# Inverting the 16x16 diagonal blocks of a triangular system on GpSimd instead of on the matrix engine

## The chip, the cores and the metric

The kernel runs on one core of one Trainium2 chip. The metric is the device time of one execution in microseconds. Three runs of the kernel before took 2997.2, 2997.67 and 3002.77 us; the median is 2997.67 us. The profiled execution took 2996.64 us, of which the span on the engines is 2994.9 us.

## The reference

One inference step of a two-layer decoder trunk: 16 meta tokens and 256 prompt tokens of one sequence, and 4 tokens of each of 8 running sequences, with a model width of 2048. Layer 0 mixes tokens by causal pooling, layer 1 by RWKV-7 time mixing; after each comes a gated MLP of width 5504 with a causal convolution of width 3. The part that matters here is the state update of the RWKV layer, for each of 32 heads of width 64:

```python
def step(S, inp):
    r_t, w_t, k_t, v_t, a_t, b_t = inp
    sa = jnp.einsum('bhvk,bhk->bhv', S, a_t)
    S = S * w_t[:, :, None, :] + sa[..., None] * b_t[:, :, None, :] + v_t[..., None] * k_t[:, :, None, :]
    y = jnp.einsum('bhvk,bhk->bhv', S, r_t)
    return S, y
```

Because `sa` of a token depends on the `sa` of every earlier token, a chunk of 64 tokens is handled as a unit lower triangular system of 64 unknowns, whose inverse is applied to all rows at once.

## The kernel before

**The stages.** Activations lie transposed, features on partitions and 304 tokens along the free dimension. The large products (pooling, the MLPs, and the projections k, v, r, o of the RWKV layer) stream their weights from HBM: each group of weights comes in four parts into `RAW`, ScalarE and VectorE split it into a high and a low half, and TensorE makes three passes. Between the projection r and the projection o lies the RWKV stage. It handles the heads in 16 pairs, two heads of 64 rows on the 128 partitions, with the tokens in 5 chunks of 64 (4 of the prompt and a tail that holds the last 16 prompt tokens and the 32 tokens of the running sequences).

**The software pipeline.** `pipeline` calls `iteration(t, ...)` on every engine. In iteration t an engine works on four pairs at once: `operands` prepares pair n = t + 1 (norms, decays, the block-diagonal tiles `BD`, their transposes, and the Gram products), `inverse` inverts the triangles of pair t, `chain` runs the chunk-by-chunk recurrence of pair j = t - 1, and `finish` applies the group norm of pair t - 2. There are 18 iterations, from -1 to 16. Twelve of them run in a hardware loop of six passes with two iterations each; the others are written out. Pair t's inverse is taken in iterations 0 to 15.

**The inverse before.** At the end of iteration t - 1 VectorE masks the Gram products into `LT` (128 x 5 chunks x 128, the strictly triangular part of two heads) and adds the identity (L1320). `XT` = `LT` times the level-0 mask (L1321) is the inverse of all 2x2 blocks. TensorE transposes it (L804), ScalarE copies the transpose to `XM` (L1000). Then come five levels, s_ = 0 to 4, which merge blocks of 2 into 4, 4 into 8, 8 into 16, 16 into 32 and 32 into 64. In each level TensorE multiplies `LT` with `XM` (L661), VectorE masks the product into `T1` (L1248), TensorE makes the new `XM` and `XT` (L672, L673), and ScalarE (chunks 0 and 1, and the tail) and VectorE (chunks 2 and 3: L1276, L1277) copy them from PSUM. The tail chunk takes part in levels 0 to 2 only, as its blocks need no more than 16 rows. The five levels are interleaved with the five chunks of the chain: level s_ and chunk s_ stand in the same pass of the loop `for s_ in range(LV)`.

**The order of the work.** Each engine executes its own program in order; a semaphore wait stops everything behind it on the same engine. TensorE's order in a pass of the loop is: the first products of the level (`t1_products`), `rows_product` of the chain, the transpose of its right-hand side, `update_products`, `sa_product`, `state_products`. After the five passes it transposes the tiles of pair t + 1, makes the group-norm sums and the last state of the chain, and then the Gram products from which VectorE makes the next `LT`. GpSimd copies v into `BD[2]`, then (finish) makes two products over 304 tokens (L1571, L1573), then spreads the last rows of the chain over nine state columns (L1551, twice two), and scales the outgoing states (L1592, L1595).

**The queue of SP.** In this stage one pass of `pair_io` serves a pair: it waits for the outgoing state (`fin_ready`, signalled behind L1595), stores it (L508), loads the second-layer weights of a later pair (L511), waits for the store, and loads the initial states of the next pair (L514). SP waits 604.8 us in all for `fin_ready`. `RAW` holds the first group of the projection o, loaded ahead of the stage; it is already split, and the space is not used again until the stage is over.

Of the kernel before, what the change touches and what calls it, by code (L numbers as in the profile page):

```python
# [32 lines left out]
TOK = PROMPT + NSEQ * TSAMPLE  # L33
# [24 lines left out]
RSTEPS = 10  # L58
# [111 lines left out]
def build(nc, W_all, L2_all, xT, params, ffnpar, consts, pool_st, shift_st, wkv_st, conv_st,  # L170
          yT, pool_out, shift_out, wkv_out, conv_out, x_spill):
# [13 lines left out]

    RAW = [sb(f"raw{q}", [128, 8 * 128]) for q in range(4)]
# [60 lines left out]
    XT = [sb(f"xt{i}", [128, CHUNKS, 128], at=at_hh) for i in range(2)]  # L247
# [4 lines left out]

    DEC, NKK, PIN, TA, TB, TC, KP, PPT = [
# [8 lines left out]
    XM = sb("xm", [128, CHUNKS, 128], at=at_h)  # L262
    T1 = sb("t1", [128, CHUNKS, 128], at=at_h)
# [55 lines left out]
    xset_ready = [sem(f"xset_ready{z}") for z in range(2)]  # L319

    LV = 5
    TAIL_LV = 3
# [111 lines left out]
    with nc.Block() as block:  # L434
# [3 lines left out]
        def _(sp):  # L438
# [65 lines left out]

            def pair_io(p, i, weights=True, states=True):
# [13 lines left out]
            pair_io(PAIRS - 3, 1)  # L519
            pair_io(PAIRS - 2, 0, weights=False)  # L520
# [16 lines left out]
        def _(pe):  # L537
# [106 lines left out]
            def iteration(t, par, operands=True, inverse=True, chain=True, finish=True):  # L644
# [3 lines left out]
                def t1_products(l, z):  # L648

                    cs = [2 * z, 2 * z + 1]  # L650
# [5 lines left out]
                    if z and l < TAIL_LV:  # L656
                        cs.append(CHUNKS - 1)
                        if l:
                            pe.wait_ge(xtail_ready, TAIL_LV * t + l)
                    for i, c in enumerate(cs):  # L660
                        mm = mm_(bank[2 + z][:, cols(i)], LT[:, c, :], XM[:, c, :], start=True, stop=True)  # L661
                    mm.then_inc(t1_mm, 1)

                def update_products(l, z):

                    cs = [2 * z, 2 * z + 1] if z < 2 else [CHUNKS - 1]
                    if z == 2 and l == 0:
                        pe.wait_ge(bonus_ready, t + 1)
                    pe.wait_ge(t1_ready, 2 * LV * t + 2 * l + min(z, 1) + 1)
                    for i, c in enumerate(cs):  # L670
# [1034 lines left out]
```

## Time and profile before

| | busy us | share of the span | instructions |
|---|---|---|---|
| profiled execution | 2996.64 | | |
| span | 2994.9 | | 58656 |
| TensorE matmul | 2810.5 | 94% | 20120 |
| TensorE weight load | 2716.6 | 91% | 20120 |
| VectorE | 1818.0 | 61% | 2889 |
| ScalarE | 1397.9 | 47% | 2477 |
| GpSimd | 478.2 | 16% | 851 |

The page cuts the span into 40 equal slices of 74.9 us each and shows the busy share of each engine in tenths. The RWKV stage lies from about 1349 to 2025 us, slices 18 to 27; the stretches before and after are the streamed products. A row of a group of instructions has the line of the kernel, the engine, the operation, the tiles written and read, the shapes, and then the sum of busy time and the mean of one instruction. A row of the timeline has its start, its duration, and the idle time before it in brackets.

### The profile page before, as it was taken

How to read it: one execution, taken by the hardware profiler on the slowest of the kernel's cores; microseconds unless marked ns; L12 is line 12 of the kernel's file. 1: busy time of each engine (PE TensorE's matmuls, PEld its weight loads, DVE VectorE, ACT ScalarE, POOL GpSimd, SP SyncE). 2: the span in 40 equal slices, each digit the busy share in tenths (PEclk: the TensorE clock that was granted, in tenths of full speed). 3: DMA queues.
4: the chain of work that ended last, by engine and by line, in shares of the span. 5: the costliest groups of instructions: out<-in, count | busy, mean ns of one | idle time of the engine just before them, and what ended most of it. 6: DMA issues, size and time to landing. Idle time of an engine off the chain costs nothing.

```text
span 2994.9 us, 58656 instructions
## 1 busy us (share of the span) xinstructions
PE 2810.5 (94%) x20120; PEld 2716.6 (91%) x20120; DVE 1818.0 (61%) x2889; ACT 1397.9 (47%) x2477; POOL 478.2 (16%) x851
## 2 busy tenths in 40 slices
PE   3899999999999699997999999979899999999997
PEld 2799999999999699996888888869899999999997
DVE  7656546554554875337888877844566546654554
ACT  1577435543453454334444444423477535543552
POOL 4212001110113100000222222212122001110112
PEclk7899999999999899999999999979999999999999
DMA  3555444444444444440000000005355544455444
GB/s 121 158 160 160 157 160 154 154 161 156 159 141 164 148 151 159 159 150 18 30 29 29 22 21 29 30 23 192 138 168 162 167 163 160 160 169 167 162 142 146
DMA packets 113650, 381.81 MB, mean 127 GB/s; under 512 B 12080, under 2 KB 22960, under 8 KB 113328
## 3 DMA queue, kind: packets, MB, share of 16 engines
q1 hardware_dynamic: 113584, 380.95, 38.7%
q8 instruction: 39, 0.64, 0.1%
q14 instruction: 27, 0.22, 0.0%
HBM read 368.30 MB, written 12.60 MB: 127 GB/s over the span
## 4 chain that ended last, share of the span: by engine, by line
PE 89%; DVE 6%; ACT 2%; issue 2%; POOL 0%; DMA 0%; DVEq 0%; ACTq 0%; POOLq 0%
PE bank L540 24%; PE bank L542 24%; PE bank L541 24%; PE bank L673 2%; PE bank L672 2%; PE bank L661 2%; PE bank L618 1%; PE bank L696 1%; PE bank L706 1%; DVE pext L1362 1%; PE bank L787 1%; ACT L975 1%; PE bank L777 1%; PE bank L778 1%; PE bank L711 1%
## 5 line engine op out<-in xcount | busy, mean ns | idle before, releaser
L1103 DVE TENSOR_TENSOR wlo<-raw,whi 128x1024 fp32r<-128x1024 f32 (+1 forms) x672 | 793.3, 1195 | 776.7 <-ACT whi L826 776.1
L540 PE MATMUL bank<-h_hi,whi 128*128 128x290 f32 (+1 forms) x3520 | 1059.7, 301 | 46.6 <-DVE h_lo L1129 39.4
L826 ACT ACTIVATE whi<-raw 128x1024 fp32r<-128x1024 f32 (+1 forms) x672 | 686.1, 1033 | 835.6 <-PE bank L542 814.5
L542 PE MATMUL bank<-h_hi,wlo 128*128 128x290 f32 (+1 forms) x3520 | 1057.4, 300 | 0.0
L541 PE MATMUL bank<-h_lo,whi 128*128 128x290 f32 (+1 forms) x3520 | 1056.4, 300 | 0.0
L540 PEld LDWEIGHTS bank<-h_hi,whi 128*128 128x128 f32 x3520 | 668.6, 190 | 50.7 <-issue 45.1
L541 PEld LDWEIGHTS bank<-h_lo,whi 128*128 128x128 f32 x3520 | 669.1, 190 | 0.0
L542 PEld LDWEIGHTS bank<-h_hi,wlo 128*128 128x128 f32 x3520 | 668.9, 190 | 0.0
L540 PE MATMUL bank<-act_hi,whi 128*128 128x304 f32 (+1 forms) x1376 | 410.1, 298 | 1.1 <-DVE act_lo L1188 1.1
L542 PE MATMUL bank<-act_hi,wlo 128*128 128x304 f32 (+1 forms) x1376 | 410.4, 298 | 0.0
L541 PE MATMUL bank<-act_lo,whi 128*128 128x304 f32 (+1 forms) x1376 | 409.7, 298 | 0.0
L1501 POOL COPY ulast<-uext 128x2 f32 x172 | 142.2, 827 | 1354.6 <-ACT uext L873 1354.6
L540 PEld LDWEIGHTS bank<-act_hi,whi 128*128 128x128 f32 x1376 | 258.6, 188 | 1.6 <-DVE act_lo L1188 1.6
L541 PEld LDWEIGHTS bank<-act_lo,whi 128*128 128x128 f32 x1376 | 258.8, 188 | 0.0
L542 PEld LDWEIGHTS bank<-act_hi,wlo 128*128 128x128 f32 x1376 | 258.6, 188 | 0.0
L1176 DVE SCALAR_TENSOR_TENSOR conv<-uext,fpar,conv 128x320 f32<-128x320 f32 (+1 forms) x344 | 187.5, 545 | 67.0 <-ACT conv L884 36.2
L673 PE MATMUL bank<-xt,t 128*128 128x128 f32 x736 | 142.7, 285 | 0.1
L884 ACT ACTIVATE conv<-uext,fpar 128x320 f32<-128x320 f32 (+1 forms) x172 | 112.2, 652 | 56.9 <-ACT uext L873 56.9
L661 PE MATMUL bank<-xm,lt 128*128 128x128 f32 x736 | 113.6, 286 | 12.0 <-ACT xm L1000 8.9
L672 PE MATMUL bank<-t,xt 128*128 128x128 f32 x608 | 118.0, 276 | 0.0
L673 PEld LDWEIGHTS bank<-xt,t 128*128 128x128 f32 x736 | 114.7, 201 | 0.3 <-DVE t L1248 0.3
L661 PEld LDWEIGHTS bank<-xm,lt 128*128 128x128 f32 x736 | 94.6, 193 | 16.6 <-ACT xm L1000 9.3
(223 smaller groups left out, 3413.1 us busy)
## 6 DMA issues: line engine op xcount, KB each, us to landing
raw<-W_all SPq DMA_DIRECT2D x648, 512.0 KB, 3.3
s0bd<-wkv_st SPq DMA_DIRECT2D x16, 512.0 KB, 3.5
raw<-W_all SPq DMA_DIRECT2D x32, 192.0 KB, 3.2
wkv_out<-sout SPq DMA_DIRECT2D x16, 288.0 KB, 2.1
l<-L_all SPq DMA_DIRECT2D x16, 256.0 KB, 2.6
x<-xT SPq DMA_DIRECT2D x4, 608.0 KB, 5.8
x_spill<-x SPq DMA_DIRECT2D x1, 2432.0 KB, 7.2
x<-x_spill SPq DMA_DIRECT2D x1, 2432.0 KB, 8.8
```

The costliest lines, as they stand in the source:

```text
L540: mm_(acc, wh, xh, start=first, stop=False)
L541: mm_(acc, wh, xl, start=False, stop=False)
L542: return mm_(acc, wl, xh, start=False, stop=last)
L618: mm = mm_(bank[2 * q + i][:, 0:TOK], RAW[q][:, w], pdiff_all[:, k, :], start=c == 0, stop=c == 3)
L661: mm = mm_(bank[2 + z][:, cols(i)], LT[:, c, :], XM[:, c, :], start=True, stop=True)
L672: mm_(bank[4 + z][:, cols(i)], XT[par][:, c, :], T1[:, c, :], start=True, stop=True)
L673: mm = mm_(bank[4 + z][:, cols(2 + i)], T1[:, c, :], XT[par][:, c, :], start=True, stop=True)
L826: activation(WHI[q][:, 0:n], RAW[q][:, 0:n], ACT.Copy).then_inc(whi_ready, 1)
L884: activation(conv[i][:, 0:w], uext[i][:, 0:w], ACT.Identity, bias=fpar[:, ds(col), 3], scale=fpar[:, ds(col), 0])\
L1103: tt(WLO[q][:, 0:n], RAW[q][:, 0:n], WHI[q][:, 0:n].bitcast(f32), ALU.subtract).then_inc(wlo_ready, 1)
L1176: ins = stt(conv[i][:, 0:w], uext[i][:, tap:tap + w], fpar[:, ds(col), tap], conv[i][:, 0:w], ALU.mult, ALU.add)
L1501: nc.gpsimd.tensor_copy(ulast[:, ds(col), 0:2], uext[i][:, p:p + 2].rearrange("p (o b) -> p o b", o=1))
```

## The change

The first three levels, which make the inverse of every 16x16 block on the diagonal, are taken from TensorE, VectorE and ScalarE. There are 8 such blocks per chunk (two heads of four), 40 per pair. Eight DMAs write the blocks from `LT` to `lane_in` in DRAM, one more brings them into `LN`, one block to a partition, 40 partitions of 256 numbers. GpSimd inverts them in place by substitution: 14 steps of two instructions, a product of a column with a row into `LP` and an addition, each instruction waiting for the one before it. One more instruction writes the transposed blocks to `LNT`. Two DMAs store both to `lane_out`, and 16 DMAs bring them to the diagonal of `XMS` (four chunks) and `XS` (five chunks), the seeds. TensorE keeps the merges of levels 3 and 4, which start from the seeds; the tail chunk is used as it comes out of the substitution. All 27 DMAs of a pair are issued by SP.

```diff
-RSTEPS = 10
+RSTEPS = 9
+B16 = 16
+LANES = 8 * 5
+LSTEPS = 2 * (B16 - 2)
...
+    at_raw = list(top)
+    XMS = sb("xmseed", [128, CHUNKS - 1, 128], at=at_raw)
+    LN, LNT = [sb(n, [LANES, B16, B16], at=at_raw) for n in ("lane", "lane_t")]
+    LP = sb("lane_p", [LANES, 64], at=at_raw)
...
+    XS = [sb(f"xseed{i}", [128, CHUNKS, 128], at=at_x) for i in range(2)]
...
     LV = 5
-    TAIL_LV = 3
+    L0, NL = 3, 2
...
+            def block_of(t, hb):
+                return t[B16 * hb:B16 * hb + B16, :, B16 * hb:B16 * hb + B16]
+
+            def lanes_in(t):
+
+                sp.wait_ge(lt_ready, t + 1)
+                for hb in range(8):
+                    sp.dma_start(lane_in[:, hb].rearrange("c s t -> s c t"), block_of(LT, hb)).then_inc(gathered, 16)
+                sp.wait_ge(gathered, 128 * (t + 1))
+                sp.dma_start(LN, lane_in.rearrange("c h s t -> (c h) s t")).then_inc(lane_loaded, 16)
+
+            def lanes_out(t, i):
+
+                sp.wait_ge(lane_done, t + 1)
+                for z, src in enumerate((LN, LNT)):
+                    sp.dma_start(lane_out[z].rearrange("c h s t -> (c h) s t"), src).then_inc(lane_stored, 16)
+                sp.wait_ge(lane_stored, 32 * (t + 1))
+                for hb in range(8):
+                    sp.dma_start(block_of(XMS, hb), lane_out[1, 0:CHUNKS - 1, hb].rearrange("c s t -> s c t")).then_inc(seeds_loaded, 16)
+                    sp.dma_start(block_of(XS[i], hb), lane_out[0, :, hb].rearrange("c s t -> s c t")).then_inc(seeds_loaded, 16)
...
+            def pair(t, i, **of):
+                lanes_in(t)
+                pair_io(t - 1, 1 - i, **of)
+                lanes_out(t, i)
+
+            lanes_in(0)
+            lanes_out(0, 0)
+            lanes_in(1)
+            lanes_out(1, 1)
             with sp.Fori(0, PAIRS // 2 - 2) as g:
-                pair_io(2 * g + 1, 1)
-                pair_io(2 * g + 2, 0)
...
+                pair(2 * g + 2, 0)
+                pair(2 * g + 3, 1)
...
                 def t1_products(l, z):
-                    if l:
-                        pe.wait_ge(xset_ready[z], LV * t + l)
-                    else:
+                    if l > L0:
+                        pe.wait_ge(xset_ready[z], NL * t + (l - L0))
+                    elif z == 0:
                         pe.wait_ge(grams_left, t + 1)
-                        pe.wait_ge(x2_ready, 2 * t + z + 1)
+                        pe.wait_ge(seeds_loaded, 256 * (t + 1))
...
                 for s_ in range(LV):
-                    if inverse:
-                        t1_products(s_, 0)
-                        if s_ == 0:
-                            t1_products(s_, 1)
                     if chain:
                         rows_product(s_)
-                    if inverse and s_:
+                    if inverse and s_ >= L0:
+                        t1_products(s_, 0)
                         t1_products(s_, 1)
...
                     pe.wait_ge(rkk_ready, n + 1)
+                    if later(n):
+                        pe.wait_ge(bonus_ready, n)
...
-                    pe.wait_ge(xt2_ready, n + 1)
-                    for c in range(CHUNKS):
-                        mm = TRANSPOSE(bank[5][:, cols(c)] if c < 4 else bank[7][:, TOK:TOK + 128], XT[m][:, c, :], ident)
-                    mm.then_inc(x2_mm, 1)
...
-                    if inverse and s_ < TAIL_LV:
-                        act.wait_ge(xtail_mm, TAIL_LV * t + s_ + 1)
-                        x_evac(6, (CHUNKS - 1,), xtail_ready)
+                    if inverse and s_ >= L0:
+                        act.wait_ge(xup_mm, 2 * NL * t + 2 * (s_ - L0) + 2)
+                        x_evac(5, (2, 3), xset_ready[1])
...
-                    link(tt(LT, LT, ident.rearrange("p (o w) -> p o w", o=1).broadcast_to([128, CHUNKS, 128]), ALU.add))
-                    tt(XT[m], LT, lev(0, CHUNKS), ALU.mult).then_inc(xt2_ready, 1)
+                    tt(LT, LT, ident.rearrange("p (o w) -> p o w", o=1).broadcast_to([128, CHUNKS, 128]), ALU.add).then_inc(lt_ready, 1)
...
             pool.wait_ge(unit_used, end("r"))
+            pool.wait_ge(wlo_ready, 4 * G["o"] + 4)
+            nc.gpsimd.memset(XMS, 0.0)
...
+                if inverse:
+                    pool.wait_ge(lane_loaded, 16 * (t + 1))
+                    for u in range(1, B16 - 1):
+                        shape = [LANES, u, B16 - 1 - u]
+                        part = LP[:, 0:shape[1] * shape[2]].rearrange("l (s t) -> l s t", s=u)
+                        rest = LN[:, 0:u, u + 1:B16]
+                        pool_link(nc.gpsimd.tensor_tensor(part, LN[:, 0:u, u:u + 1].broadcast_to(shape),
+                                                          LN[:, u:u + 1, u + 1:B16].broadcast_to(shape), ALU.mult))
+                        pool_link(nc.gpsimd.tensor_tensor(rest, rest, part, ALU.add))
+                    one = ones[0:LANES, 0:B16].rearrange("l (o t) -> l o t", o=1).broadcast_to([LANES, B16, B16])
+                    nc.gpsimd.tensor_tensor(LNT, LN.rearrange("l s t -> l t s"), one, ALU.mult).then_inc(lane_done, 1)
+                    pool.wait_ge(lane_done, t + 1)
                 if chain:
                     pool.wait_ge(sa_ready, CHUNKS * j + CHUNKS)
```

The new work of GpSimd stands behind the two products of `finish` and ahead of the spreading of the chain's rows. `pool_link` signals a semaphore and waits for it.

## Rows read from the trace of the kernel before

**Rows 1.** The page's 40 slices, for TensorE and its granted clock, in tenths.

```profile
PE   3899999999999699997999999979899999999997
...
PEclk7899999999999899999999999979999999999999
```

**Rows 2.** The instruction that completes `LT`: durations in ns, first and last start.

```profile
L1320 DVE TENSOR_TENSOR lt<-lt,con x16: 824/824/826, 1369.1 to 1947.2; 128x640 f32<-128x640 f32 x16
```

**Rows 3.** Busy time by stretch: one iteration's two halves, before and from level 3.

```profile
1596.08:1615.64 19.56, 17.89 (x139) 16.12 (x138) 17.65 (x35) 10.62 (x33) 4.32 (x8) 1.00 0.17 55
1615.64:1635.43 19.79, 19.78 (x134) 17.60 (x132) 13.76 (x34) 7.33 (x18) 4.74 (x4) 0.91 0.00 0
```

**Rows 4.** The timeline of one iteration: start, duration, engine, line (all in us).

```profile
1595.25 0.82 DVE L1320 TENSOR_TENSOR lt<-lt,con 128x640 f32<-128x640 f32 x1
...
1605.61 0.83 POOL L1571 TENSOR_TENSOR yy<-yy,r_all 128x304 f32<-128x304 f32 x1 [2.64 <-ACT yy L966]
...
1606.62 0.88 POOL L1573 TENSOR_TENSOR r_all<-yy,k_all 128x304 f32 x1 [0.17 <-POOL yy L1571]
...
1615.64 0.53 PEld L661 LDWEIGHTS bank<-xm,lt 128*128 128x128 f32 x4
...
1634.60 0.83 DVE L1320 TENSOR_TENSOR lt<-lt,con 128x640 f32<-128x640 f32 x1
```

**Rows 5.** Groups of the inverse in the RWKV stage, and the chain's pitch of one product.

```profile
L673 PE MATMUL bank<-xt,t 128*128 128x128 f32 x736 | 142.7, 285 | 0.1
L672 PE MATMUL bank<-t,xt 128*128 128x128 f32 x608 | 118.0, 276 | 0.0
...
L661 PE MATMUL bank<-xm,lt 128*128 128x128 f32 x736 | 113.6, 286 | 12.0 <-ACT xm L1000 8.9 <-DVE xt L1277 2.9 <-ACT xt L937 0.2
...
L1248 DVE TENSOR_TENSOR t<-bank,con 128x256 f32<-128x256 f32 (+1 forms) x160 | 72.8, 462 | 29.5 <-PE bank L661 28.3
...
1607.20 0.22 PE bank L672 x2
```

**Rows 6.** DMAs: issue durations on SP in ns or us, and median us to landing.

```profile
L514 SPq DMA_DIRECT2D s0bd<-wkv_st x15: 327/333/343, 1446.8 to 1986.5; - x15
...
4.58 0.69 SPq L460 DMA_DIRECT2D pext<-pool_st  x1
...
wkv_out<-sout SPq DMA_DIRECT2D x16, 288.0 KB, 2.1
...
pool_out<-pext SPq DMA_DIRECT2D x1, 1336.0 KB, 11.2
...
shift_out<-shift_last SPq DMA_DIRECT2D x1, 72.0 KB, 1.6
shift_prev<-shift_st SPq DMA_DIRECT2D x1, 64.0 KB, 1.7
```

**Rows 7.** GpSimd by shape: the smallest two-input instruction, larger ones, and copies.

```profile
L360 POOL TENSOR_TENSOR xx<-shift_prev,h x1: 315/315/315, 995.5 to 995.5; 128x48 f32<-128x48 f32 x1
...
L1571 POOL TENSOR_TENSOR yy<-yy,r_all 128x304 f32<-128x304 f32 x16 | 13.3, 831 | 46.2 <-ACT yy L966 46.2
...
L369 POOL TENSOR_TENSOR win<-pext 128x1752 f32<-128x1752 f32 x2 | 6.6, 3304 | 10.5 <-DVE pext L1362 10.5
...
L1501 POOL COPY ulast<-uext 128x2 f32 x172 | 142.2, 827 | 1354.6 <-ACT uext L873 1354.6
...
L1502 POOL COPY ulast<-uext 128x16 f32 x172 | 36.0, 209 | 0.0
```

**Rows 8.** Busy time by stretch, for the granted clock (the number behind the five engines).

```profile
1360.00:1362.00 2.00, 0.50 (x3) 0.50 (x4) 1.94 (x5) 0.00 (x0) 0.00 (x0) 0.50 0.00 0
...
1366.00:1368.00 2.00, 2.00 (x13) 2.00 (x13) 0.29 (x2) 0.00 (x0) 1.78 (x4) 0.62 0.00 0
...
1624.00:1626.00 2.00, 2.00 (x11) 2.00 (x11) 1.73 (x4) 0.94 (x3) 0.00 (x0) 0.50 0.00 0
...
1983.00:2007.00 24.00, 18.28 (x68) 14.30 (x67) 5.01 (x10) 4.53 (x16) 2.97 (x4) 0.55 0.11 35
```

More of the change, by code:

```diff
@@ L246, in build @@
     STK = [sb(f"stk{i}", [128, CHUNKS, 3, C], at=at_hh) for i in range(2)]
-    XT = [sb(f"xt{i}", [128, CHUNKS, 128], at=at_hh) for i in range(2)]
+    XT = [sb(f"xt{i}", [128, CHUNKS - 1, 128], at=at_hh) for i in range(2)]
     PP = [sb(f"pprod{i}", [128, TOK], at=at_hh) for i in range(2)]
@@ L319, in build @@
     xset_ready = [sem(f"xset_ready{z}") for z in range(2)]
+    gate_seen, lt_ready, gathered, lane_loaded, lane_done, lane_stored, seeds_loaded = [
+        sem(n) for n in "gate_seen lt_ready gathered lane_loaded lane_done lane_stored seeds_loaded".split()]
     LV = 5
-    TAIL_LV = 3
+    L0, NL = 3, 2
     X_BEFORE = [0, 16, 64, 80, 128]
@@ L648, in t1_products @@
                 def t1_products(l, z):
-                    cs = [2 * z, 2 * z + 1]
-                    if l:
-                        pe.wait_ge(xset_ready[z], LV * t + l)
-                    else:
+                    if l > L0:
+                        pe.wait_ge(xset_ready[z], NL * t + (l - L0))
+                    elif z == 0:
                         pe.wait_ge(grams_left, t + 1)
-                        pe.wait_ge(x2_ready, 2 * t + z + 1)
[L656 to L661, printed above, removed]
+                        pe.wait_ge(seeds_loaded, 256 * (t + 1))
+                    for i in range(2):
+                        c = 2 * z + i
+                        mm = mm_(bank[2 + z][:, cols(i)], LT[:, c, :], (XM if l > L0 else XMS)[:, c, :], start=True, stop=True)
                     mm.then_inc(t1_mm, 1)
                 def update_products(l, z):
[L666 to L670, printed above, removed]
+                    pe.wait_ge(t1_ready, 2 * NL * t + 2 * (l - L0) + z + 1)
+                    xt = XT[par] if l > L0 else XS[par]
+                    for i in range(2):
+                        c = 2 * z + i
                         if l < LV - 1:
-                            mm_(bank[4 + z][:, cols(i)], XT[par][:, c, :], T1[:, c, :], start=True, stop=True)
-                        mm = mm_(bank[4 + z][:, cols(2 + i)], T1[:, c, :], XT[par][:, c, :], start=True, stop=True)
-                    mm.then_inc(xtail_mm if z == 2 else xup_mm, 1)
+                            mm_(bank[4 + z][:, cols(i)], xt[:, c, :], T1[:, c, :], start=True, stop=True)
+                        mm = mm_(bank[4 + z][:, cols(2 + i)], T1[:, c, :], xt[:, c, :], start=True, stop=True)
+                    mm.then_inc(xup_mm, 1)
                 def rows_product(c):
@@ L1271, in iteration @@
                         steps_n[s_]()
-                    if inverse:
-                        vec.wait_ge(xup_mm, 2 * LV * t + 2 * s_ + 2)
-                        two = lambda o: bank[5][:, o:o + 256].rearrange("p (c n) -> p c n", c=2)
-                        if s_ < LV - 1:
-                            copy(XM[:, 2:4, :], two(0))
-                        copy(XT[par_][:, 2:4, :], two(256)).then_inc(xset_ready[1], 1)
                     if chain and s_ < CHUNKS - 1:
@@ L1596, in iteration @@
                     pool.wait_ge(fin_ready, j + 1)
-            pipeline(iteration, pool.Fori, steps, 1)
+            pipeline(iteration, pool.Fori, steps, 1 + LSTEPS)
             square_sums(3)
```

58 lines of the change are left out of this document (24 added, 34 removed).

## The prediction, written before the changed kernel ran

> **What bounds the kernel now.** Read the 40 slices first: TensorE is at 9 tenths nearly everywhere, and the RWKV stage (slices 18 to 27) is no exception [rows 1]. The change touches only that stage, so the rest is left as it is. Next the rhythm of the stage: `LT` is completed 16 times, from 1369.1 to 1947.2 us, so one pair takes (1947.2 - 1369.1) / 15 = 38.5 us [rows 2]. Then one iteration in two halves [rows 3]: from the completion of `LT` to level 3, and from level 3 to the next `LT`. TensorE is busy for 17.89 of 19.56 us in the first and for 19.78 of 19.79 us in the second; VectorE follows with 17.65 and 13.76 us. So before the change TensorE sets the period, closely followed by VectorE.
>
> The timeline gives the fixed points that the change has to meet [rows 4]: `LT` complete at 1595.25 + 0.82 = 1596.07, the first product of level 3 at 1615.64, the next `LT` complete at 1635.43. This pair's period is 39.36 us, a little over the mean; I carry the second half, 19.8 us, and put the first at 38.5 - 19.8 = 18.7 us. Everything that the new path does between `LT` and the seeds is free if it fits into 18.7 us. If it doesn't, the iteration becomes a closed loop: `LT`, the trip through DRAM and GpSimd, levels 3 and 4, the Gram products, the next `LT`. There is only one `LT`, and the next substitution can't start before it is complete, so nothing of this loop overlaps with itself.
>
> **What is removed.** A product stands in the trace as two passes. Per pair L661 and L673 have 736 / 16 = 46 passes, so 23 products each, and L672 has 608 / 16 = 38, so 19 [rows 5]. Kept are 8, 8 and 4. That leaves out 15 + 15 + 15 = 45 products and 5 transposes; at 0.22 us a product [rows 5] and half for a transpose it is 9.9 + 0.6 = 10.5 us of TensorE per pair. VectorE loses six of ten L1248 at 0.46 us, 2.8 us, and the copies and the level-0 mask besides. None of this is on the path once the loop above sets the period, except the mask instruction of 0.8 us and the first two L1248. ScalarE takes over the copies of the second bank in two levels. I put that at nothing: it is idle for 12.5 of the 19.8 us of the second half [rows 3], and VectorE, which made these copies behind its own row work, wasn't earlier. Without that cover it would be about 0.4 us a copy, three a pair, 16 x 1.2 = 19 us. The new wait for `bonus_ready` is for a product of the iteration's first pass and is long past when TensorE comes to it: nothing.
>
> **What is added, in the order of the loop, from `LT` complete.**
>
> 1. The gather. SP issues 8 DMAs. An issue takes 0.33 us for a simple shape and 0.69 us for the most cut-up one in the trace (2048 pieces) [rows 6]; these have 80 pieces of 64 B in three dimensions, and I take 0.40. Landing, counted from the issue, takes 1.6 to 2.1 us [rows 6]; I take 1.9 and 0.15 for the wait behind it. So 7 x 0.40 + 2.05 = 4.9 us, and 1.9 us for the load of `LN`: 6.8 us.
> 2. GpSimd has to be free. Its new work stands behind L1573, which ends at 1607.50, 11.4 us after `LT` [rows 4]. Ahead of it VectorE sheds the mask instruction (0.82) and two L1248 (0.89), and ScalarE two copies, of which I count 0.4. So GpSimd arrives at 11.4 - 2.1 = 9.3 us. That is later than 6.8, and 2.5 us of the gather's uncertainty is hidden by it. `pair_io` between the two halves of SP's work waits for `fin_ready`, which comes about 5 us behind `LT`, and for its store (2.1 us); it is over before the substitution is.
> 3. The substitution: 28 instructions on u x (15 - u) elements, 40 in the mean, each waiting for the one before. The smallest two-input instruction in the trace has 48 elements and takes 0.315 us; L1573 stands 0.17 us behind the one it waits for [rows 4, 7]. I take 0.30 + 0.17 = 0.47 us: 13.2 us. Bounds: 0.25 + 0.08 = 0.33 from below, near the 0.209 us of the 16-element copy; 0.45 + 0.17 = 0.62 from above, for short rows inside the instruction. The transposing instruction has 256 elements; between 48 (0.315) and 304 (0.831) lies 0.75, with its wait 0.9. Together 14.1 us, bounds 9.8 and 18.4.
> 4. The store: two DMAs and the wait, 0.40 + 1.7 + 0.15 = 2.25 us.
> 5. The seeds: 16 DMAs, 15 x 0.40 + 1.9 + 0.15 = 8.0 us; with 0.33 it is 6.7, with 0.69 it is 12.7.
> 6. TensorE stands in pass 3 at the wait for `seeds_loaded`; behind it on its engine stand the rest of the chain, the transposes, the Gram products and the sums. VectorE's row work of passes 3 and 4 stands behind L1248 too. All of them wait.
>
> The seeds are there 9.3 + 14.1 + 2.25 + 8.0 = 33.6 us after `LT`, against 18.7 before, 14.9 us later.
>
> 7. The second half. It was 19.8 us at a granted clock of 0.91 [rows 3]. One `rows_product` (0.9 us) is made ahead of the wait and leaves it; the cover that it gave to the first L1248 goes too, 0.5 us. But TensorE now comes to it after some 18 us of nearly nothing. After such a stretch, at 1360 us, the clock was 0.50, and it came back to full only in the stretch 1366 to 1368, some 6 us of work later; in the last iterations, with few products, it stayed at 0.55 [rows 8]. The first 6 us at half of the speed do 3 us less work. The clock also sinks at 1624 already today [rows 8], so that part is not new. So 19.8 - 0.4 + 3.1 = 22.5 us. Bounds: 19.0 without any loss of clock, 28 with the low clock all through.
>
> The Trainium skill, "TensorE: Matmul & The Clock Gate", section "HAM oscillation — how this bites in real kernels", describes just this pattern, work in pieces separated by waits for a DMA, and says that each piece then starts cold. By that rule the fall repeats in all 16 pairs; a reader who trusts only the second half's own row would put it at 19.4 us, and the whole at 3231 us.
>
> **The sum.** The period becomes 33.6 + 22.5 = 56.1 us, 17.6 us more than 38.5. It is paid 16 times: 15 periods and the last pair, which waits for its seeds in the same way. 16 x 17.6 = 282 us. At the start of the stage GpSimd now waits for the last split of the group for o and clears `XMS`; that comes about 2 us later than what it waited for. 2996.64 + 282 + 2 = 3281 us for an execution like the profiled one, which lies 1 us under the median shown. I say 3281.
>
> With all low ends the period is 9.3 + 9.8 + 2.1 + 6.7 + 19.0 = 46.9 us and the time 3133 us. With all high ends it is 9.6 (the gather at 0.69 an issue, which then decides) + 18.4 + 3.0 + 12.7 + 28 = 71.7 us and the time 3530 us. Even the low ends are slower than before: 27 DMAs with four landings can't be folded into 18.7 us together with 28 dependent instructions.
>
> **The rivals.**
>
> *The trip is hidden (the other side).* The place is TensorE's wait in pass 3, and the point is 18.7 us from `LT`, or about 28 us in a new, shorter period. Then TensorE's saving of 10.5 us is what remains: 2997 - 16 x 10.5 = 2829 us. For it speaks that TensorE is full today [rows 3] and that GpSimd and SP are nearly idle. Against it: four landings at 1.6 us are 6.4, the other 23 issues at 0.33 are 7.6, the substitution at its low end 9.8, which is 23.8 us before a wait or a delay of GpSimd is counted, and both products of `finish` come first.
>
> *Small pieces cost more than issues.* 64 B pieces don't occur among the groups above. `pool_out` moved 2048 pieces in 11.2 us on 16 engines, below 90 ns a piece on each [rows 6]; the seeds have 72 pieces on each, at most 6.4 us, hidden by 6 us of issues but for little. If a small piece costs twice that and they are spread evenly, the seeds take some 5 us more, and the gather (40 pieces on each, 6.4 us) passes GpSimd's arrival by about 1: 16 x 6 = 96 us more, 3377 us.
>
> The Trainium skill, "DMA: Bandwidth & Descriptors", section "Specifications", says that below 512 B a DMA engine reads, modifies and writes; by that rule this rival is the likely case, and no row here shows such a piece.
>
> *GpSimd is held up by VectorE.* A copy of two elements took 0.827 us in the mean, one of 16 elements 0.209 [rows 7]: the same small work stretched fourfold where VectorE works beside it. If half of the 28 steps are stretched by 0.6 us, it is 8.4 us a pair, 134 us: 3415 us. Against it: once TensorE stands, VectorE stands as well.
>
> *The clock holds.* Then the second half is 19.4 us and the period 53.0: 2996.6 + 16 x 14.5 + 2 = 3231 us.
>
> **Chances.** My forecast (3281, between 3250 and 3330) 0.47; the clock holds or an issue or a step is nearer its low end (3130 to 3250) 0.20; small pieces 0.15; GpSimd held up 0.12; hidden 0.03; a trip that costs just what the removed work gives 0.03. Only the last two aren't slower. The range of 8 in 10 is 3160 to 3430: it takes in the rival of the clock, that of the pieces and that of GpSimd. About 0.2% is what can be told from no change here. Slower 0.94, within 0.2% 0.03, faster 0.03.
>
> **What would show it.** The period of L1320: 56 us. In the idle time of TensorE's loads at the first product of level 3: about 15 us a pair on a DMA into the seeds. On GpSimd 28 instructions in a row at about 0.47 us from start to start. SP: 0.40 us from issue to issue. The clock: 0.5 in the first half of an iteration and at the start of level 3. I am wrong in the main point if the first product of level 3 waits less than 5 us, or if the period is under 42 us; wrong in the terms if GpSimd's steps are under 0.33 or over 0.62 us, or if the seeds take over 13 us from the first issue to the wait's end.

## The result, and the profile after

The changed kernel took 3205.26 us (median of 4 runs, 3202.80 to 3210.37), the kernel before 2999.85 (4 runs on the same chip): a ratio of 1.0687, 95% interval 1.0668 to 1.0705. The forecast was 3281 us, in a range of 3160 to 3430: slower, as forecast, and 76 us less so. The profiled execution took 3210.37 us, with a span of 3208.6 us at a mean granted clock of 0.894; before it was 2994.9 us at 0.969. The spans differ by 213.7 us.

The slices of the changed kernel, against [rows 1]: TensorE busy and its granted clock.

```profile
PE   4899999999996999847676767666989999999997
...
PEclk7899999999998999967676766676999999999999
```

All of the loss lies where the stage lies: slices 17 to 27, counted from 0, now stand at 6 or 7, busy share and clock alike, but for a busy share of 4 where the stage begins.

The completion of `LT`, the steps on GpSimd, and the DMAs on SP, in the changed kernel (durations in ns: min, median, max; first and last start in us), against [rows 2, 6, 7].

```profile
L1330 DVE TENSOR_TENSOR lt<-lt,con x16: 824/824/826, 1372.3 to 2146.1; 128x640 f32<-128x640 f32 x16
...
L1592 POOL TENSOR_TENSOR lane_p<-lane x224: 205/257/822, 1380.9 to 2165.8; 40x14 f32<-40x14 f32 x16, 40x36 f32<-40x36 f32 x16, 40x50 f32<-40x50 f32 x16, 40x56 f32<-40x56 f32 x16
...
L1594 POOL TENSOR_TENSOR lane<-lane,lane_p x224: 204/270/853, 1381.2 to 2166.1; 40x14 f32<-40x14 f32 x16, 40x36 f32<-40x36 f32 x16, 40x50 f32<-40x50 f32 x16, 40x56 f32<-40x56 f32 x16
...
L1596 POOL TENSOR_TENSOR lane_t<-lane,ones x16: 818/827/835, 1390.2 to 2166.4; 40x256 f32<-40x256 f32 x16
...
L534 SPq DMA_DIRECT2D xseed<-lane_out x128: 417/426/429, 1393.3 to 2176.0; - x128
...
DMA to landing us min/median/max: 1.6/1.6/1.9
```

The period of `LT` is (2146.1 - 1372.3) / 15 = 51.59 us, against 38.54 before. The difference, 13.05 us, times 16 pairs is 209 of the 213.7 us. 56.1 us had been forecast. The mean period hides one thing: the first two periods are shorter (42.5 and 48.1 us, and 30.5 for the first one before), as not all of the four pairs' work is there yet. Pairs 3 to 15 take 52.5 us in the mean, against 39.2 before.

Where the period goes is read from one pair. The timeline of the changed kernel (start, duration, engine, line):

```profile
1672.15 0.82 DVE L1330 TENSOR_TENSOR lt<-lt,con 128x640 f32<-128x640 f32 x1
...
1673.01 3.60 SPq L522 DMA_DIRECT2D lane_in<-lt  x8
...
1677.67 0.29 SPq L524 DMA_DIRECT2D lane<-lane_in  x1
...
1682.61 0.82 POOL L1584 TENSOR_TENSOR r_all<-yy,k_all 128x304 f32 x1 [0.17 <-POOL yy L1582]
1683.61 0.20 POOL L1592 TENSOR_TENSOR lane_p<-lane 40x14 f32<-40x14 f32 x1 [0.17 <-POOL r_all L1584]
1683.89 0.20 POOL L1594 TENSOR_TENSOR lane<-lane,lane_p 40x14 f32<-40x14 f32 x1
...
1693.53 0.83 POOL L1596 TENSOR_TENSOR lane_t<-lane,ones 40x256 f32<-40x256 f32 x1
...
1694.38 0.31 SPq L530 DMA_DIRECT2D lane_out<-lane  x1
...
1696.23 0.32 SPq L533 DMA_DIRECT2D xmseed<-lane_out  x1
...
1704.84 1.44 PE L697 MATMUL bank<-xmseed,lt 128*128 128x128 f32 x5 [10.76 <-DMA xseed<-lane_out]
```

`LT` is complete at 1672.97. The substitution starts 10.6 us later, and what it waited for last is L1584, GpSimd's own earlier work, not the gather: 3.60 + 0.29 us of issues and two landings were over by then. 28 steps and the transposing instruction end at 1694.36, 10.75 us later. The store takes 1.87 us up to the first seed issue, the seeds 8.6 us up to TensorE's first product of level 3. That is 31.9 us from `LT` to level 3, and it is nearly the same in all of pairs 3 to 15 (31.5 to 32.2, 31.9 in the mean). The second half isn't the same: 19.5 to 20.0 us in eight of these pairs and 22.2 in five, 20.7 in the mean. (Over all 15 periods, with the short first ones, the two means are 31.4 and 20.2.) The last bracket is the verdict on the whole: TensorE had been idle for 10.76 us, with a DMA into the seeds as releaser. Over the 16 pairs the page puts 182.0 us of idle time ahead of L697 (11.4 a pair).

Stretches of the changed kernel, against [rows 3, 8] (TensorE, its loads, VectorE, ScalarE, GpSimd busy, granted clock): the first half of the pair before the one in the timeline, in three parts, the second half of that pair, and the second half of the pair in the timeline.

```profile
1621.56:1632.00 10.44, 6.38 (x21) 4.17 (x20) 7.95 (x15) 3.27 (x10) 4.25 (x8) 0.70 0.39 111
1632.00:1642.80 10.80, 8.25 (x27) 6.30 (x27) 6.03 (x12) 5.17 (x13) 8.60 (x29) 0.50 0.00 0
1642.80:1653.43 10.63, 0.00 (x0) 0.00 (x1) 0.02 (x1) 0.00 (x0) 0.15 (x1) 0.50 0.09 15
1653.43:1672.97 19.54, 19.23 (x127) 16.66 (x127) 12.17 (x27) 6.70 (x17) 5.07 (x4) 0.93 0.00 0
1704.84:1727.01 22.17, 21.85 (x127) 19.68 (x127) 12.06 (x27) 6.70 (x17) 5.01 (x4) 0.78 0.00 0
```

In the third stretch no engine computes: the pair stands still for the seeds. The clock is at its lower level, 1.2 GHz, when level 3 begins, and the second halves differ with how long it stays there: 19.54 us at a mean of 0.93 and 22.17 at 0.78, for the same 127 passes. In the longer one it is low for the first 6 us and falls once more later:

```profile
1708.84:1710.84 2.00, 2.00 (x11) 2.00 (x11) 0.33 (x1) 0.83 (x3) 0.00 (x0) 0.50 0.00 0
1710.84:1712.84 2.00, 1.69 (x15) 1.55 (x14) 0.35 (x1) 0.88 (x3) 0.00 (x0) 0.97 0.00 0
...
1714.84:1716.84 2.00, 2.00 (x12) 2.00 (x11) 1.10 (x3) 0.28 (x1) 0.00 (x0) 0.50 0.00 0
```

### The profile page after: what moved, and what is told of

It reads as the page before. It is cut to its first block, busy times and chain, and to the rows that moved or that the text cites. A ratio compares the mean times of both kernels' runs of the same rounds, so it can differ in the third digit from the quotient of the medians.

```text
span 3208.6 us, 56134 instructions
## 1 busy us (share of the span) xinstructions
PE 2770.3 (86%) x18600; PEld 2639.6 (82%) x18600; DVE 1726.4 (54%) x2633; ACT 1352.1 (42%) x2285; POOL 612.6 (19%) x1318
## 4 chain that ended last, share of the span: by engine, by line
PE 80%; POOL 6%; DVE 5%; SPq 3%; issue 3%; DMA 2%; ACT 2%; POOLq 0%; DVEq 0%; ACTq 0%
PE bank L580 22%; PE bank L582 22%; PE bank L581 22%; POOL lane L1594 2%; POOL lane_p L1592 2%; PE bank L697 2%; SPq L533 2%; SPq L534 1%; PE bank L708 1%; PE bank L658 1%; PE bank L731 1%; DMA xseed<-lane_out 1%; DMA lane_out<-lane_t 1%; PE bank L741 1%; DVE pext L1371 1%
## 5 line engine op out<-in xcount | busy, mean ns | idle before, releaser
L697 PE MATMUL bank<-xmseed,lt 128*128 128x128 f32 x128 | 33.1, 440 | 182.0 <-DMA xseed<-lane_out 182.0
L697 PEld LDWEIGHTS bank<-xmseed,lt 128*128 128x128 f32 x128 | 28.5, 328 | 187.1 <-DMA xseed<-lane_out 132.0
L972 ACT ACTIVATE rhs<-bank 128x128 f32<-128x128 f32 x80 | 21.9, 274 | 333.2 <-PE bank L737 333.2
L1265 DVE TENSOR_TENSOR t<-bank,con 128x256 f32<-128x256 f32 x64 | 27.2, 424 | 211.9 <-PE bank L697 211.7
L1562 POOL TENSOR_TENSOR sax<-sa,con 64x576 f32<-64x576 f32 x32 | 43.0, 1342 | 354.3 <-ACT sa L978 353.3
```

Source lines behind the costliest of these rows:

```text
L697: mm = mm_(bank[2 + z][:, cols(i)], LT[:, c, :], (XM if l > L0 else XMS)[:, c, :], start=True, stop=True)
```

## The experiments

All ratios are against the kernel before on the same chip, with 95% intervals. "Period" is that of the instruction that completes `LT`, first to last start over 15. In diffs, lines that begin with a space are context.

### Is the loop what sets the time?

**The substitution ahead of `finish`.** On GpSimd the new block stands before the two instructions of `finish`:

```
+ if inverse:  ... 28 steps, the transposing instruction ...
  if finish:   ... L1582, L1584 ...
- if inverse:  ... 28 steps, the transposing instruction ...
# ScalarE
- if finish and s_ == 1:
+ if finish and s_ == LV - 1:
```

> The changed kernel, with GpSimd's substitution moved ahead of its two products of finish (ScalarE's wait for them moves from pass 1 to the last pass). In the trace of the changed kernel the substitution starts 10.6 us after LT is complete, although its data are in place after about 6.2 us: GpSimd waits for finish. Theory A (the loop is closed and every microsecond before the seeds counts once a pair): the first product of level 3 comes 4.3 us earlier, the period falls from 51.6 to about 47.4 us and the time from 3205 to about 3138 us. Rival B (the GpSimd order is hidden by something else on the way, such as SP's own order): the period stays within 1 us of 51.6 and the time above 3190 us.

3147.02 us (2 runs), ratio 1.0491 (1.0470 to 1.0512), 9 us above the 3138 expected. The period fell from 51.59 to (2087.2 - 1372.0) / 15 = 47.68 us. In its timeline:

```profile
1657.12 0.82 DVE L1330 TENSOR_TENSOR lt<-lt,con 128x640 f32<-128x640 f32 x1
...
1664.37 0.24 POOL L1585 TENSOR_TENSOR lane_p<-lane 40x14 f32<-40x14 f32 x1 [0.28 <-DMA lane<-lane_in]
```

The first step comes 6.4 us after `LT`, and its releaser is now the load of `LN`. The gate went from 10.6 to 6.4, the period by 3.9 us: the loop is closed, and what GpSimd gains the period gains.

**Without the steps.** The 28 steps are left out; the 27 DMAs and the transposing instruction stay.

```
- LSTEPS = 2 * (B16 - 2)
+ LSTEPS = 0
- for u in range(1, B16 - 1): ... two tensor_tensor a turn ...
```

> The changed kernel without the 28 instructions of the substitution (the blocks go round as they are, the transposing instruction stays), so the output isn't the reference's. Theory A (closed loop): 28 steps of 0.35 us, 9.9 us a pair, leave the loop and nothing takes their place: period 41.7 us, time 3205 - 16 x 9.9 = 3047 us, which is still slower than the kernel before. Rival B (once the trip is shorter, TensorE's chain of passes 0 to 2, which takes about 18 us after LT at the low clock, becomes the bound): period 42 us or more only if passes 0 to 2 end after the seeds; the wait of level 3 for the seeds would then be near zero.

3046.31 us (2 runs), ratio 1.0155 (1.0135 to 1.0175), period (1986.8 - 1370.0) / 15 = 41.12 us. Taking out about 9.8 us of dependent GpSimd work took 10.5 us off the period. It is still over the 38.54 of before, but the DMAs are hardly to blame for that: from the third pair on TensorE waits only 0.3 to 1.1 us for the seeds. Level 3 begins 21.8 us after `LT`, and the open loop below shows that passes 0 to 2 alone take 20.8 us at the low clock. Rival B of the expectation is thus nearly reached.

**Six DMAs instead of 27.** The whole matrices go to DRAM and back in one DMA each way, and the diagonal blocks are picked there by a stride of 16 * 128 + 16 elements.

```
- for hb in range(8): sp.dma_start(lane_in[:, hb]..., block_of(LT, hb))
+ sp.dma_start(whole(lane_in), LT)
- for hb in range(8): ... block_of(XMS, hb) ... block_of(XS[i], hb) ...
+ sp.dma_start(XMS, whole(lane_out[1])[:, 0:CHUNKS - 1, :])
+ sp.dma_start(XS[i], whole(lane_out[0]))
```

> The changed kernel with 6 DMAs a pair instead of 27: LT is stored whole to DRAM in a layout in which the 40 blocks lie one constant stride apart, one DMA fetches the blocks, two store them into whole, zeroed matrices, two load the whole matrices XMS and XS. Theory A (the price of the seeds is 15 issues of 0.47 us by SP, not the pieces or the bytes): from the first issue of the seeds to level 3 it takes about 3 us instead of 8.6; the gather is hidden by GpSimd's finish in any case; period 51.6 - 5.6 = 46 us, time about 3116 us. Rival B (bytes and pieces rule: 288 KB more to load per matrix pair): the landing grows to 4 us or more, and the period stays above 48 us.

3133.42 us (2 runs), ratio 1.0445 (1.0424 to 1.0466), 17 us above what had been expected, period (2073.3 - 1371.2) / 15 = 46.81 us. Its DMA issues (KB each, median us to landing):

```profile
lane_in<-lt SPq DMA_DIRECT2D x16, 320.0 KB, 2.5
xseed<-lane_out SPq DMA_DIRECT2D x16, 320.0 KB, 3.5
...
xmseed<-lane_out SPq DMA_DIRECT2D x16, 256.0 KB, 2.8
```

Eight times the bytes and each landing longer, and yet from the first seed issue to level 3 it is 4.1 us instead of 8.6 (3 had been expected: the landing of 320 KB was put too low). The seeds' price was the 16 issues in a row, not the bytes. The store became 1.0 us longer (2.86 us from the end of the transposing instruction to the first seed issue, 1.87 in the changed kernel), so the way from `LT` to level 3 is 3.8 us shorter (28.1 us in pairs 3 to 15); the other 1.0 us came from the second half, which took 19.5 to 19.8 us in all of these pairs.

### What does the low clock cost?

**34 idle products before the seed wait**, into a bank that nobody reads.

```
+ pe.wait_ge(bonus_ready, t + 1)
+ for _ in range(WARM): mm_(bank[6][:, 0:128], LT[:, 0, :], LT[:, 0, :], start=True, stop=True)
  pe.wait_ge(seeds_loaded, 256 * (t + 1))
```

> The changed kernel with 34 products of 128 columns into a free bank ahead of TensorE's wait for the seeds, which fill most of the 10.8 us in which it has nothing to do. They change no value. Theory A (my forecast put 3.1 us a pair on the low clock): the granted clock is 1.0 when level 3 starts, level 3's first eight products take 1.0 instead of 1.9 us, and the second half becomes about 2.5 us shorter: 3205 - 40 = 3165 us. Rival B (the second half is bound by dependences between the engines, so the clock costs little): the clock is 1.0 and the time falls by less than 12 us.

3208.54 us (4 runs), ratio 1.0697 (1.0679 to 1.0715), no change. It decides nothing, as the timeline of this kernel shows:

```profile
1694.34 7.77 PE L697 MATMUL bank<-lt 128*128 128x128 f32 x68
1705.28 2.08 PE L701 MATMUL bank<-xmseed,lt 128*128 128x128 f32 x8 [3.17 <-DMA xseed<-lane_out]
```

The products were over in 7.77 us, and after 3.17 us of standing still level 3 began low again: 2.08 us for 8 passes. Neither expectation had that case.

**54 idle products.** The same with `WARM = 54`.

> As the run with 34 idle products, but with 54. With 34 they ended 3.2 us ahead of the seeds, the clock had fallen again when level 3 began, and the time didn't change, so that run decides nothing. With 54 products TensorE is busy up to the seeds. Theory A (low clock costs the second half about 2.5 us a pair): the granted clock is 1.0 at the first product of level 3 and the time falls to about 3165 us. Rival B (dependences between engines bind the second half): the time stays within 12 us of 3205 us, or rises if the products run past the seeds.

3191.92 us (4 runs), ratio 1.0650 (1.0632 to 1.0667), period (2127.6 - 1370.3) / 15 = 50.49 us. In its timeline (here `LT` is complete at 1667.30 and again at 1718.58), and in the second half behind it:

```profile
1688.17 12.28 PE L697 MATMUL bank<-lt 128*128 128x128 f32 x108
1700.28 1.06 PE L701 MATMUL bank<-xmseed,lt 128*128 128x128 f32 x8
```

```profile
1700.28:1718.58 18.30, 17.99 (x129) 15.20 (x127) 12.18 (x27) 6.69 (x17) 5.07 (x4) 1.00 0.00 0
```

Now the clock holds all through (1.00) and the 8 passes take 1.06 us and not 2.08. The kernel gains only 13.3 us, 0.8 a pair (1.1 in the period), which lies between the two expectations. But that is a difference of two things, and the pairs tell them apart:

| pairs 3 to 15 | `LT` to level 3 | second half |
|---|---|---|
| changed kernel | 31.9 us | 20.7 us (19.5 to 22.2) |
| 54 idle products | 33.0 us | 18.3 us (18.28 to 18.30) |

The idle products run past the seeds. The last seed is issued at 1697.40 and lands 1.6 us later, at 1699.0; level 3 begins at 1700.28 without a wait, right behind the idle products. That costs 1.1 us a pair. The second half itself becomes 2.4 us shorter. So the low clock in the second half costs 2.4 us a pair in the mean, where I had charged 3.1, and 0.8 to 1.1 is what is left of the gain.

### What would the change give without the trip?

**Open loop.** No DMAs, no substitution, no seed wait; `XMS` and `XS` stay zero. Everything else of the change stays.

```
- lanes_in(t) ... lanes_out(t, i)
- pe.wait_ge(seeds_loaded, 256 * (t + 1))
- (GpSimd) pool.wait_ge(lane_loaded, ...) ... 28 steps, transposing ...
```

> The changed kernel without the trip: no DMA of the blocks, no substitution, no wait for the seeds; the seeds stay zero, so the output isn't the reference's. TensorE, VectorE and ScalarE do exactly the work of the changed kernel. Theory A (my rival of the hidden trip, with TensorE as the bound): the period is 28 us and the time 2829 us. Rival B (once TensorE's filler is gone, the chain of the recurrence through TensorE, VectorE and ScalarE is the bound: a pass took 6.2 us in the changed kernel at the low clock and 5.46 us in the last iteration): period 31 to 35 us and time 2880 to 2945 us. Either way it shows the most that this change can ever give.

3000.98 us (8 runs), ratio 1.0011 (1.0001 to 1.0022); period (1949.1 - 1369.8) / 15 = 38.62 us. Both expectations missed: 45 products a pair and their copies are gone, no wait has come, and the time is that of before. In pairs 3 to 15 the period is even longer, 40.0 us against 39.2; the first one is shorter, 21.4 against 30.5, and evens that out. The stretch of passes 0 to 2 in this kernel, and a like one in the kernel before:

```profile
1635.00:1650.50 15.50, 12.35 (x42) 9.09 (x41) 9.11 (x16) 6.58 (x18) 2.18 (x4) 0.51 0.20 70
```

```profile
1600.00:1615.60 15.60, 15.33 (x123) 14.12 (x122) 13.76 (x27) 9.04 (x28) 4.16 (x8) 1.00 0.21 69
```

A third of the passes (42 for 123) lasts four fifths of the busy time, because the granted clock is 0.51 and not 1.00. The passes are a chain of dependent small steps: their first `rhs,xt` products stand at 1634.48, 1640.71, 1646.49 and 1652.68 us here, 6.1 us apart in the mean, and at 1601.95, 1607.48, 1612.91 and 1618.63 before, 5.6 us apart.

**Open loop with idle products.** The same, with seven products a pass into an unread bank in passes 0 to 2.

```
+ fill = lambda k: [mm_(bank[5][:, 0:128], ident, ident, start=True, stop=True) for _ in range(k if inverse and s_ < L0 else 0)]
+ fill(2) ... fill(2) ... fill(3)
```

> The run without the trip (its output isn't the reference's either), with 7 idle products put into each of passes 0 to 2, of the 15 that the change took out there. The run without the trip took 3001 us, with a granted clock of 0.5 in passes 0 to 2, and a pass took 6.1 us where the kernel before took 5.5 with its full load. Theory A (the removed products had kept TensorE's clock up, and without them the recurrence runs through a TensorE at half speed): with the idle products the clock is 1.0 in passes 0 to 2, a pass takes about 4.7 us, the period falls from 38.6 to 34 us and the time to about 2930 us. Rival B (the recurrence is bound by ScalarE, VectorE and the waits between engines, at either clock): the clock rises and the time stays above 2985 us, or it rises, as idle products delay the recurrence's own.

2955.40 us (4 runs), ratio 0.9858 (0.9842 to 0.9875), period (1905.7 - 1369.9) / 15 = 35.72 us. A stretch and the passes' first products in this kernel, and the time from `LT` to level 3 in another pair:

```profile
1654.00:1672.00 18.00, 15.97 (x118) 13.93 (x117) 12.61 (x24) 9.33 (x26) 2.57 (x6) 1.00 0.19 60
...
1574.68:1593.85 19.17, 14.69 (x90) 12.63 (x90) 13.87 (x26) 7.97 (x21) 4.26 (x8) 0.91 0.17 56
```

```profile
1653.75 0.49 PE L734 MATMUL bank<-rhs,xt 128*128 128x128 f32 x2
...
1658.39 0.49 PE L734 MATMUL bank<-rhs,xt 128*128 128x128 f32 x2
...
1663.25 0.49 PE L734 MATMUL bank<-rhs,xt 128*128 128x128 f32 x2 [0.49 <-ACT rhs L969]
...
1668.77 0.39 PE L734 MATMUL bank<-rhs,xt 128*128 128x128 f32 x2
```

In the pair shown first the clock is back at 1.00, and the passes take 4.6, 4.9 and 5.5 us, 5.0 in the mean. So it is in six of pairs 3 to 15, which reach level 3 in 17.6 to 17.9 us; in the other seven the mean clock is 0.91 and it takes 19.1 to 19.2 us, still less than the 20.8 of the open loop. Work that nobody needs makes the kernel 46 us faster than the open loop without it. The direction is that of the theory that the clock had eaten the gain; 2930 had been expected. It is also the most that any run here shows: with a free inverse of the diagonal blocks and a clock that is mostly kept the change would bring about 43 us (ratio 0.9858), not the 168 of the rival "hidden". Of the 43 us the first, short period gives 10.8; pairs 3 to 15 take 36.9 us against 39.2. Other numbers and places of idle products were not tried.

### ScalarE copies both banks

**On the kernel before.** The copies of the second bank go from VectorE to ScalarE in all five levels; nothing else changes.

```
+ (ScalarE) act.wait_ge(xup_mm, 2 * LV * t + 2 * s_ + 2)
+           x_evac(5, (2, 3), xset_ready[1])
- (VectorE) vec.wait_ge(xup_mm, 2 * LV * t + 2 * s_ + 2)
-           copy(XM[:, 2:4, :], two(0)) ... copy(XT[par_][:, 2:4, :], two(256)) ...
```

> The kernel before with one part of the change alone: ScalarE copies the second bank too (chunks 2 and 3), in all five levels, instead of VectorE. Theory A (my forecast put this part at nothing, since TensorE is the bound and both engines have room): within 10 us of the kernel before, 2990 to 3010 us. Rival B (VectorE's queue is on the path of the last third of the iteration, since it is 89% busy in the first half): 2995 - 16 x 1.2 = 2976 us or less. Rival C (ScalarE, which also copies the chain's rows, becomes late by two copies of 0.4 us a level): 3020 us or more.

2980.53 us (4 runs), ratio 0.9942 (0.9925 to 0.9958), period (1930.5 - 1371.0) / 15 = 37.30 us, 1.24 less. I had put it at nothing; rival B's 2976 comes nearest. TensorE's waits between 1400 and 1900 us, in the kernel before and in this one (us in total, times, longest):

```profile
PE bank L804 <- DVE xt L1321: 10.2, 13, 0.8
PE bank L661 <- ACT xm L1000: 7.0, 13, 0.6
PE bank L763 <- DVE xt L1277: 3.8, 5, 0.8
PE bank L706 <- ACT rhs L945: 1.6, 9, 0.4
```

```profile
PE bank L804 <- DVE xt L1318: 10.9, 14, 0.8
PE bank L661 <- ACT xm L1003: 7.7, 14, 0.6
PE bank L706 <- ACT rhs L945: 5.0, 13, 0.4
```

The wait for VectorE's copy (L1277) is gone, 3.8 us, but the wait for ScalarE's right-hand side (L945) has grown by 3.4, so these waits don't explain the 18 us. The clock doesn't either: the kernel before has pairs at a granted clock of 1.00 too, and they take 39.12 us (1635.43 to 1674.55) against 37.82 here (1628.79 to 1666.61). What the copies stood in the way of stays open. Of the kernels that leave nothing out this one is the fastest, faster than before and after.

**On the changed kernel**, the other way round: VectorE copies the second bank in levels 3 and 4.

```
- (ScalarE) act.wait_ge(xup_mm, 2 * NL * t + 2 * (s_ - L0) + 2)
-           x_evac(5, (2, 3), xset_ready[1])
+ (VectorE) the same wait; copy(XM[:, 2:4, :], two(0)), copy(XT[par_][:, 2:4, :], two(256))
```

> The changed kernel with one part undone: VectorE copies the second bank in levels 3 and 4 again, behind its row work. Theory A (part of why the second half took 19.8 us and not 22.5 is that VectorE's three copies, 1.2 us a pair, were on the path of the last third, as the kernel before lost 17 us when ScalarE took over all nine): the period grows by about 1 us, time 3215 to 3230 us. Rival B (in the changed kernel VectorE has room, so the copies are hidden): within 6 us of 3205 us.

3208.78 us (4 runs), ratio 1.0704 (1.0687 to 1.0722), period (2144.1 - 1370.3) / 15 = 51.59 us, just that of the changed kernel. In the changed kernel VectorE is busy for only 12 of the second half's 20 to 22 us (the stretches above), and it doesn't matter who copies.

### How far the trip can be shortened

**Combined.** Substitution ahead of `finish` and of the copies into `bd_v`, six DMAs, and `LN` stored while its transpose is made.

```
+ pool.sem_inc(lane_done, 1)        # LN is complete, LNT comes next
+ sp.wait_ge(lane_done, 2 * t + 1);  sp.dma_start(blocks(lane_out[0]), LN)
+ sp.wait_ge(lane_done, 2 * t + 2);  sp.dma_start(blocks(lane_out[1]), LNT)
```

> The changed kernel with the two shortcuts together: 6 DMAs a pair through whole matrices, and the substitution first in GpSimd's order, ahead of its copies of v and of finish; the plain blocks are stored while the transposed ones are still made. Theory A (the terms of the closed loop add up): from LT to the substitution 4.7 us, 9.8 for the steps, 1.0 for the transposed blocks, 1.7 for the store, 3.0 for the seeds, 19.6 for the second half: period 39.8 us, time 3000 to 3025 us, no better than the kernel before (its period is 38.5). Rival B (the wait is then so short that the clock stays up and the second half shrinks by 2 us or more): 2985 us or less, faster than before.

3034.91 us (4 runs), ratio 1.0126 (1.0109 to 1.0142), period (1979.8 - 1370.6) / 15 = 40.61 us, where 39.8 and at most 3025 us had been expected. In its timeline:

```profile
1674.08 2.07 PE L707 MATMUL bank<-xmseed,lt 128*128 128x128 f32 x8 [0.16 <-DMA xmseed<-lane_out]
```

`LT` was complete at 1653.29, so level 3 begins 20.8 us behind it, and TensorE waited for the seeds for 0.16 us only: passes 0 to 2, slow at the low clock, were as late. In no other of pairs 3 to 15 did it wait longer than 0.2 us. From here a shorter trip gives nothing, and the kernel is still 37 us over the one before: its two halves take 20.7 and 20.2 us in pairs 3 to 15, against 19.6 and 19.5 in a pair of before whose clock is 1.00. Not tried: a second buffer for `LT` with the merges of a pair moved behind the Gram products of the next, which would take the trip out of the loop altogether. By the open loop it would come to about the time of before, or to 2955 us with idle products.

## Why the prediction was right, and where its sizes were off

**The closed loop: right.** The forecast's main point was that `LT`, trip, levels 3 and 4, Gram products and the next `LT` form a loop that overlaps with nothing of itself, and that is what the runs show: the pair's trip takes 31.9 us, TensorE waits on a DMA 11.4 us a pair, and each of the three experiments that shorten the loop, by 4, 10 and 4 us, takes about as much off the period. The point from which it decides was put too low at 18.7 us: that took one pair's second half from a mean that holds the short first period. The pair's own first half was 19.6 us [rows 3], and in the changed kernel, at the low clock, passes 0 to 2 alone take 20.8 (open loop).

**The gate: 9.3 us forecast, 10.6 measured.** I had let L1573's successor come 2.1 us earlier for the work that VectorE and ScalarE shed. It ended 10.46 us behind `LT` against 11.43 before [rows 4], only 1.0 earlier. I put that down to the low clock on that way (0.70 in the first stretch above), which no run tests; and the step's own link (0.17) comes on top. That the gather is hidden by it was right: with the substitution first, its first step, released by the load of `LN`, stands 6.4 us after `LT`, and 6.8 had been forecast.

**The steps: 14.1 us forecast, 10.75 measured, the first mis-sized term.** I took 0.30 us for an instruction and 0.17 for its link [rows 4, 7]. They took 0.20 to 0.29 us but for single ones, and the link was about 0.08 us, which I had only as a lower bound: the 0.17 of [rows 4] belongs to 128 partitions and 304 elements. From start to start it is 0.35 us. The transposing instruction took 0.83 and not 0.75. Worth 3.4 us a pair.

**Store and seeds: 2.25 and 8.0 us forecast, 1.87 and 8.6 measured.** An issue took 0.43 us and stood 0.47 from the next, instead of 0.40. The landing was 1.6 us for 80 pieces of 64 B.

**The rival of the small pieces: falls.** (Its 6.4 us for the gather should have been 7.2, 40 pieces at twice 90 ns.) A DMA of 5 KB in 64 B pieces landed in 1.5 to 1.6 us, no longer than 64 KB did before (1.7) [rows 6]. The Trainium skill, "DMA: Bandwidth & Descriptors", section "Specifications", has the engine read, modify and write below 512 B; whatever that costs here, it isn't seen beside the issues.

**GpSimd held up by VectorE: falls.** Of 448 steps on L1592 and L1594 single ones took up to 0.85 us (one of 0.43 and one of 0.67 in the pair shown), but the medians are 0.257 and 0.270.

**The second half: 22.5 us forecast, 20.7 measured in pairs 3 to 15, the second mis-sized term.** The mechanism was right: each of the 128 passes of level 3's first products takes 420 ns or more, against 275 in most of them with 54 idle products, so the clock is low whenever level 3 begins. Both parts of the term were too large. The low clock costs 2.4 us and not 3.1: the second half falls from 20.7 to 18.3 us when the clock is kept. And what it is added to is 18.3 us and not 19.4. That the row it came from had a granted clock of 0.91 explains little of this, as a pair of before with a clock of 1.00 took 19.5 us for its second half (1655.06 to 1674.55); so what the change took out of this half or moved within it was worth 1.2 us and not the 0.4 that I took off. Which part of it brings that, no run tells. The rule of the Trainium skill, "TensorE: Matmul & The Clock Gate", section "HAM oscillation — how this bites in real kernels", that each piece starts cold is borne out by the 0.50; the price came from my reading of the rows.

**The sum.** In the mean over all 15 periods the trip took 31.4 us and the second half 20.2: 2.2 and 2.3 us a pair less than forecast, 4.5 * 16 = 72 of the 76 us. In pairs 3 to 15 it is 1.7 and 1.8; the rest is the two short first periods, which the forecast didn't set apart.

**ScalarE's copies at nothing: right for the changed kernel, wrong as reasoned.** The grounds given were room on ScalarE and that VectorE "wasn't earlier" before. On the kernel before this part alone, there with nine copies a pair instead of three, gives 18 us (2998.09 to 2980.53). In the changed kernel nothing of it is left.

**The rival "hidden" at 2829 us: price wrong.** It multiplied TensorE's saved 10.5 us by 16. The open loop gave 0 us, and with the clock mostly kept 43. The removed products stood in TensorE's idle time between the steps of the recurrence, in part; and they kept the clock up. A full TensorE [rows 3] was taken for the bound where part of its work was filler.

## What to carry to other kernels

A trip through DRAM and another engine is free only if it is shorter than the work beside it that does not depend on it: add up landings and dependent instructions first (here 32 us against 19 to 21), and look for the one buffer that closes the loop. Before counting removed TensorE products as time, ask whether they stood in gaps of a dependent chain: then they may be what keeps the granted clock at its upper level; here taking them out gave nothing. And read an experiment's gain pair by pair: the idle products gained 2.4 us in one half and lost 1.1 in the other, and the difference looked like a small price of the clock. Run the parts of a bundled change by themselves: here the small part, on its own, makes the kernel 0.6% faster, while the bundle makes it 6.9% slower.

## What the runs showed of the hardware

- GpSimd, two-input instructions on 40 partitions: 0.20 us for 14 elements, 0.28 to 0.29 for 56, 0.83 for 256, with about 0.08 us to the next one that waits for it.
- SP issues a DMA of 64 to 80 pieces in three dimensions in 0.43 us, 0.47 from start to start; 64 B pieces landed in 1.5 to 1.6 us, 320 KB in 2.5 to 3.5 (medians).
- A recurrence of small dependent products took 6.1 us a pass in the mean at a granted clock of 0.51, and 5.0 at 1.00 with idle products in its gaps.
- The same 127 passes of the second half took 18.3 us at a granted clock of 1.00, 19.5 to 20.0 at 0.91 to 0.93, and 22.2 at 0.78. Having begun low it could fall again: in the pair shown it was at 0.97 at 1710.84 to 1712.84 us and at 0.50 at 1714.84 to 1716.84.
- Idle products that end 3.17 us before the wait does left the clock low for what followed (2.08 us for 8 passes); products right up to it left it high (1.06).
- The two instructions that form `AR` on VectorE took 0.47 us where they ran alone and 1.42 beside GpSimd's 1.3 us instruction L1562 on `sax`. That was seen in the trace, not tested.
